# A hybrid decoder layer on eight cores: differential heads in rounds of two steps

### What does this kernel compute?

```python
x = x + 0.5 * swiglu(rmsnorm(x, ffn1_norm[l]), ffn1_gate[l], ffn1_up[l], ffn1_down[l])
h = rmsnorm(x, mix_norm[l])
proj = h @ w_in[l]
dq, dk, dv, gq, gk, gv = jnp.split(proj, splits, axis=-1)
# each differential head, q1,q2,k1,k2 of 64 dims and v of 128, causal:
s = jnp.einsum('bqhcd,bkhcd->bhcqk', qblk, k).astype(jnp.float32) * scale
p = jax.nn.softmax(jnp.where(mask, s, -jnp.inf), axis=-1)
attn = p[:, :, 0] - lam * p[:, :, 1]
a_out = jnp.einsum('bhqk,bkhe->bqhe', attn.astype(v.dtype), v)
a_out = rmsnorm(a_out, subln_gain[l]) * (1.0 - lambda_init)
# b_out: eight dilated sliding-window heads, three branches each
x = x + jnp.concatenate([a_out, b_out], axis=-1) @ w_out[l]
x = x + 0.5 * swiglu(rmsnorm(x, ffn2_norm[l]), ffn2_gate[l], ffn2_up[l], ffn2_down[l])
```

### What does the change do?

The 160 differential steps of a sequence are grouped into 80 rounds of two. TensorE now runs both scores of a round, then a whole item, half an item (256 tokens), a turn or nothing, then the products of both steps of the round in front. The items' places are set anew by a table of halves. ScalarE and VectorE follow the same rounds. Dilated units stay in rounds of one step with a lag of three. The diff, cut to its core:

```diff
-FILL = fill_plan()
-
-TURN = [None] * NS
-USE_ITEM, USE_TURN, USES = {}, {}, []
...
+ROUNDS = [(_i, _i + 1) for _i in range(0, UNIT0[4], 2)] + [(_i,) for _i in range(UNIT0[4], NS)]
+NR = len(ROUNDS)
+DIL0 = UNIT0[4] // 2
+
+PRODUCTS = [ROUNDS[_r - 1] if 0 < _r < DIL0 else () for _r in range(NR)]
+PRODUCTS[DIL0], PRODUCTS[DIL0 + 1] = (UNIT0[4] - 2,), (UNIT0[4] - 1,)
+for _r in range(DIL0 + LAG, NR):
+    PRODUCTS[_r] = (ROUNDS[_r][0] - LAG,)
...
+USES = [Use("p", _k) for _k in range(PRE)]
+FILL = [[] for _ in range(NR)]
+RMS = [None] * NR
 
 
 def use_plan():
-    for k in range(PRE):
-        USE_ITEM[k] = len(USES)
-        USES.append("p")
+
     due = []
-    for i in range(NS):
-        if FILL[i] is not None:
-            USE_ITEM[FILL[i]] = len(USES)
-            USES.append("p")
-        elif due and i >= due[0][0]:
-            TURN[i] = due.pop(0)[1]
-            USE_TURN[TURN[i]] = len(USES)
-            USES.append("t")
-        if STEPS[i].kind == "A" and STEPS[i].last:
-            due.append((i + 10, 4 * STEPS[i].u + STEPS[i].qt))
+    for r, steps in enumerate(ROUNDS):
+        u = STEPS[steps[0]].u
+        if u < 4:
+            local = r - UNIT0[u] // 2
+            counts = [0, 1, 1, 1, 0, 1, 0, 0, 1, 0, 0, 1, 0, 1, 0, 1] if u == 0 else [2, 2, 2, 2, 0, 2, 0, 1, 1, 2, 0, 2, 1, 1, 1, 1, 0, 2, 2]
+            counts += [0] * (20 - len(counts))
+            h = (16 if u == 0 else 0) + sum(counts[:local])
+            if counts[local] == 1:
+                FILL[r].append(Use("p", 12 * (u + 1) + h // 2, h % 2))
+            elif counts[local] == 2:
+                FILL[r].append(Use("p", 12 * (u + 1) + h // 2))
+        elif u < NU - 1:
+            local = steps[0] - UNIT0[u]
+            order = (0, 1, 2, 3, 4, 5, 6, 7, 9, 10, 11, 12)
+            if local in order:
+                FILL[r].append(Use("p", 12 * (u + 1) + order.index(local)))
+        if due and r >= due[0][0] and not FILL[r]:
+            FILL[r].append(Use("t", due.pop(0)[1]))
+        st = STEPS[steps[-1]]
+        if st.kind == "A" and st.last:
+            tile = 4 * st.u + st.qt
+            due.append((r + (5 if r + 1 < DIL0 else 9), tile))
+            RMS[r + (3 if r + 1 < DIL0 else 5)] = tile
+        USES.extend(FILL[r])
...
-ROPE_AT = {UNIT0[0] + 20: 1}
+for _n, _w in enumerate(USES):
+    _w.n = _n
+
+ITEMS = running(_w.kind == "p" for _w in USES)
+TURNS = running(_w.kind == "t" for _w in USES)
+USE_ITEM = {_w.which: _w.n for _w in USES if _w.kind == "p"}
+USE_TURN = {_w.which: _w.n for _w in USES if _w.kind == "t"}
+
+
+
+ROPE_AT = {14: 1}
 for _u in range(1, NU - 1):
-    ROPE_AT[UNIT0[_u] + (32 if _u < 4 else 13)] = _u + 1
+    ROPE_AT[UNIT0[_u] // 2 + 16 if _u < 4 else DIL0 + UNIT0[_u] - UNIT0[4] + 12] = _u + 1
...
+        t0 = 512 * idx + 256 * (w.part or 0)
         if kind < 2:
             for dc in range(8):
-                ins = e.matmul(bank, lhsT=win[:, w, dc, :], rhs=hT[:, dc, idx * 512:(idx + 1) * 512], start=dc == 0, stop=dc == 7)
+                ins = e.matmul(bank[:, 0:w.width], lhsT=win[:, n, dc, :], rhs=hT[:, dc, t0:t0 + w.width], start=dc == 0, stop=dc == 7)
         else:
-            for b in range(4):
-                t0 = idx * 512 + b * 128
+            for b in range(w.width // 128):
                 for dc in range(8):
-                    ins = e.matmul(bank[:, b * 128:(b + 1) * 128], lhsT=hT[:, dc, t0:t0 + 128], rhs=win[:, w, dc, :],
+                    ins = e.matmul(bank[:, 128 * b:128 * b + 128], lhsT=hT[:, dc, t0 + 128 * b:t0 + 128 * b + 128], rhs=win[:, n, dc, :],
                                    start=dc == 0, stop=dc == 7)
         ins.then_inc(pe_u, 1)
...
+    def pe_values(e, s, i):
+        if STEPS[i].kind == "A":
+            pe_values_diff(e, s, i)
+        elif STEPS[i].kind != "d16":
+            pe_values_dil(e, s, i)
+
     def pe_mixer(e, s):
-        for item in range(PRE):
-            pe_item(e, s, item)
-        for i in range(NS + LAG):
-            if i < NS:
+        for w in USES[:PRE]:
+            pe_item(e, s, w)
+        for r in range(NR):
+            for i in ROUNDS[r]:
                 pe_scores(e, s, i)
-                if FILL[i] is not None:
-                    pe_item(e, s, FILL[i])
-                if TURN[i] is not None:
-                    pe_turn_tile(e, s, TURN[i])
-            if i >= LAG:
-                kind = STEPS[i - LAG].kind
-                if kind == "A":
-                    pe_values_diff(e, s, i - LAG)
-                elif kind != "d16":
-                    pe_values_dil(e, s, i - LAG)
+            for w in FILL[r]:
+                if w.kind == "p":
+                    pe_item(e, s, w)
+                else:
+                    pe_turn_tile(e, s, w)
+            for i in PRODUCTS[r]:
+                pe_values(e, s, i)
+        for i in range(NS - LAG, NS):
+            pe_values(e, s, i)
 
...
     def act_mixer(e, s):
-        for item in range(PRE):
-            act_item(e, s, item)
-        for i in range(NS + LAG + 1):
-            ends = i >= LAG + 1 and STEPS[i - LAG - 1].kind != "A" and STEPS[i - LAG - 1].last
+        for w in USES[:PRE]:
+            act_item(e, s, w)
+        for r in range(NR):
+            i = ROUNDS[r][0] - LAG - 1
+            ends = i >= UNIT0[4] and STEPS[i].last
             if ends:
-                act_den(e, s, i - LAG - 1)
-            if i < NS:
-                act_exp(e, s, i)
+                act_den(e, s, i)
+            for k in ROUNDS[r]:
+                act_exp(e, s, k)
             if ends:
-                act_rec(e, s, i - LAG - 1)
-            if i < NS and FILL[i] is not None:
-                act_item(e, s, FILL[i])
-            if i >= 6 and STEPS[i - 6].kind == "A" and STEPS[i - 6].last:
-                act_rms(e, s, 4 * STEPS[i - 6].u + STEPS[i - 6].qt)
+                act_rec(e, s, i)
+            for w in FILL[r]:
+                if w.kind == "p":
+                    act_item(e, s, w)
+            if RMS[r] is not None:
+                act_rms(e, s, RMS[r])
+        for i in range(NS - LAG - 1, NS):
+            if STEPS[i].last:
+                act_den(e, s, i)
+                act_rec(e, s, i)
 
...
         dve_rope(e, s, 0)
-        for i in range(NS + LAG + 2):
-            if 1 <= i <= NS and TURN[i - 1] is not None:
-                dve_turned(e, s, TURN[i - 1])
-            if LAG + 1 <= i < NS + LAG + 1:
-                dve_blocks(e, s, i - LAG - 1)
-            if i >= LAG + 2 and STEPS[i - LAG - 2].kind != "A" and STEPS[i - LAG - 2].last:
-                dve_div(e, s, i - LAG - 2)
-            if 1 <= i <= NS and STEPS[i - 1].masked:
-                dve_mask(e, s, i - 1)
-            if i in ROPE_AT:
-                dve_rope(e, s, ROPE_AT[i])
+        for r in range(NR):
+            if r < DIL0:
+                for i in ROUNDS[r]:
+                    if STEPS[i].masked:
+                        dve_mask(e, s, i)
+            for w in FILL[r]:
+                if w.kind == "t":
+                    dve_turned(e, s, w)
+            for i in PRODUCTS[r]:
+                dve_blocks(e, s, i)
+            if r >= DIL0:
+                i = ROUNDS[r][0]
+                if i - LAG - 1 >= UNIT0[4] and STEPS[i - LAG - 1].last:
+                    dve_div(e, s, i - LAG - 1)
+                dve_mask(e, s, i)
+            if r in ROPE_AT:
+                dve_rope(e, s, ROPE_AT[r])
+        for i in range(NS - LAG - 1, NS):
+            if STEPS[i].last:
+                dve_div(e, s, i)
```

More of the change, by code:

```diff
@@ L114 @@
 TILE_OF = running(st.last for st in STEPS)
[L117 to L130, removed]
@@ L133, with __init__ @@
-FILL = fill_plan()
-TURN = [None] * NS
-USE_ITEM, USE_TURN, USES = {}, {}, []
+ROUNDS = [(_i, _i + 1) for _i in range(0, UNIT0[4], 2)] + [(_i,) for _i in range(UNIT0[4], NS)]
[5 more added lines that the diff above has]
+    PRODUCTS[_r] = (ROUNDS[_r][0] - LAG,)
+class Use:
+    def __init__(self, kind, which, part=None):
+        self.kind, self.which, self.part = kind, which, part
+        self.width = 512 if part is None else 256
+        self.n = None
@@ L158 @@
 NUSE = len(USES)
-ITEMS = running(w == "p" for w in USES)
-TURNS = running(w == "t" for w in USES)
-ROPE_AT = {UNIT0[0] + 20: 1}
+for _n, _w in enumerate(USES):
[5 more added lines that the diff above has]
+ROPE_AT = {14: 1}
 for _u in range(1, NU - 1):
-    ROPE_AT[UNIT0[_u] + (32 if _u < 4 else 13)] = _u + 1
+    ROPE_AT[UNIT0[_u] // 2 + 16 if _u < 4 else DIL0 + UNIT0[_u] - UNIT0[4] + 12] = _u + 1
 def build_nc():
@@ L315, in wait_taken @@
     def wait_taken(e, s, n):
-        if USES[n] == "p":
+        if USES[n].kind == "p":
             e.wait_ge(act_pj, s * ITEMS[NUSE] + ITEMS[n + 1])
@@ L608, in pe_ffn_body, with pe_item, pe_turn_tile @@
                     pe_y_block(e, f, g, b)
-    def pe_item(e, s, item):
-        u, k = divmod(item, 12)
+    def pe_item(e, s, w):
+        u, k = divmod(w.which, 12)
         kind, idx = divmod(k, 4)
[L614 to L617, removed]
```

(62 more changed lines are left out.)

### Where does the old version spend its time?

The page is one execution under the profiler, slowest core; times in us unless marked ns, Lnnn a source line. Parts: engine busy times, 40 slices in busy tenths (PEclk is TensorE's granted clock), DMA queues, the critical chain, the costliest instruction groups (busy, mean ns, idle before and its releaser), DMA issues.

```text
span 3022.6 us, 54473 instructions; the slowest of 8 cores (3011.6 to 3022.6 us)
## 1 busy us (share of the span) xinstructions
PE 2843.6 (94%) x19216; PEld 1427.8 (47%) x19216; DVE 1286.2 (43%) x2331; ACT 1093.7 (36%) x1726; POOL 289.7 (10%) x364
## 2 busy tenths in 40 slices
PE   4899999889999999999998999999889989999999
PEld 2444444555555444444443444445555454444444
DVE  2443344354443523444354543253544345433335
ACT  3111114577656621111370111166676555111114
POOL 0111010010100011111110011100111010111100
PEclk8899999999999999999998999999999999999999
DMA  7333332211234343323457333501223142333332
GB/s 160 46 43 40 38 34 30 57 23 26 47 60 110 47 67 35 42 32 41 69 177 171 40 39 42 56 29 33 29 29 61 57 104 27 40 42 43 43 36 112
DMA packets 296770, 170.47 MB, mean 56 GB/s; under 512 B 258240, under 2 KB 262464, under 8 KB 296512
## 3 DMA queue, kind: packets, MB, share of 16 engines
q0 software_dynamic: 247936, 86.00, 26.1%
q1 hardware_dynamic: 48576, 81.00, 8.4%
HBM read 215.19 MB, written 25.17 MB: 80 GB/s over the span
## 4 chain that ended last, share of the span: by engine, by line
PE 83%; DVE 5%; issue 4%; DMA 4%; ACT 3%; DVEq 0%; SPq 0%; POOL 0%; ACTq 0%; POOLq 0%
PE pall L559 20%; PE pall L565 19%; PE pall L580 19%; PE pall L630 7%; PE pall L768 4%; PE pall L689 4%; PE pall L635 3%; DMA U<-ffn_up 2%; PE pall L661 2%; PE pall L667 2%; PE pall L717 1%; PE pall L541 1%; ACT U L911 1%; DVE junk L1177 1%; DVE U L1182 1%
## 5 line engine op out<-in xcount | busy, mean ns | idle before, releaser
L879 ACT ACTIVATE U<-pall 128x512 f32<-128x512 f32 x352 | 210.5, 599 | 1417.1 <-PE pall L559 1416.9
L559 PE MATMUL pall<-hT,U 128*128 128x512 bf16 x2816 | 679.0, 385 | 21.1 <-DMA U<-ffn_gate 12.0
L565 PE MATMUL pall<-hT,U 128*128 128x512 bf16 x2816 | 673.1, 382 | 7.6 <-DMA U<-ffn_up 7.5
L1033 DVE TENSOR_TENSOR U<-U,pall 128x512 bf16<-128x512 f32 x352 | 241.9, 688 | 993.1 <-PE pall L565 953.3
L580 PE MATMUL pall<-U 128*128 128x512 bf16 x2816 | 619.0, 380 | 0.0
L1024 DVE SCALAR_TENSOR_TENSOR x_sb<-pall,x_sb 128x512 f32<-128x512 f32 x640 | 440.0, 691 | 119.1 <-DVE x_sb L1024 71.4
L911 ACT ACTIVATE U<-pall 128x1024 bf16<-128x1024 f32 (+1 forms) x472 | 422.8, 933 | 146.7 <-PE pall L667 76.9
L559 PEld LDWEIGHTS pall<-hT,U 128*128 128x128 bf16 x2816 | 277.7, 99 | 362.2 <-issue 38.4
L565 PEld LDWEIGHTS pall<-hT,U 128*128 128x128 bf16 x2816 | 277.3, 99 | 348.7 <-issue 22.9
L580 PEld LDWEIGHTS pall<-U 128*128 128x128 bf16 x2816 | 274.3, 98 | 323.9 <-issue 2.3
L1148 DVE TENSOR_TENSOR U<-U,maskb 128x1024 bf16<-128x1024 bf16 (+1 forms) x280 | 143.2, 515 | 280.7 <-ACT U L911 280.6
(11 more groups left out here) (82 smaller groups left out, 1691.3 us busy)
## 6 DMA issues: line engine op xcount, KB each, us to landing
U<-ffn_gate POOLq DMA_DIRECT2D x88, 256.0 KB, 4.4
U<-ffn_up POOLq DMA_DIRECT2D x88, 256.0 KB, 6.2
U<-ffn_down POOLq DMA_DIRECT2D x88, 256.0 KB, 6.5
x_sb<-x SPq DMA_DIRECT2D x32, 512.0 KB, 11.2
y<-U SPq DMA_DIRECT2D x32, 512.0 KB, 3.2
U<-w_in POOLq DMA_DIRECT2D x48, 256.0 KB, 6.2
U<-U SPq DMA_DIRECT2D x128, 64.0 KB, 2.0
x_sb<-v_turn SPq DMA_DIRECT2D x16, 512.0 KB, 4.7
```

The source lines that it names most:

```text
L559: ins = e.matmul(pb[k], lhsT=wg_r[:, c % 3, dc, :], rhs=hT[:, dc, ts], start=dc == 0, stop=dc == 7)
L565: ins = e.matmul(pb[2 + k], lhsT=wu_r[:, c % 3, dc, :], rhs=hT[:, dc, ts], start=dc == 0, stop=dc == 7)
L879: e.activation(out=sg[:, k, :], in_=pb[k], func=AF.Silu).then_inc(act_silu, 1)
L1033: e.tensor_tensor(out=aT[:, c % 8, tq * 512:(tq + 1) * 512], in0=sg[:, k, :], in1=pb[2 + k], op=ALU.mult).then_inc(dve_aT, 1)
```

### What were the times without the change?

| | before |
|---|---|
| time, median of 3 runs (lowest, highest) | 3465.25 us (3019.97, 3482.26) |
| the profiled execution's own time | 3024.76 us |
| its span, slowest core | 3022.6 us |
| spans of the 8 cores | 3011.6 to 3022.6 us |
| mean granted TensorE clock | 0.980 to 0.982 |
| PE, PEld, DVE, ACT, POOL busy | 94%, 47%, 43%, 36%, 10% |
| chain that ended last: PE, DVE, issue, DMA, ACT | 83%, 5%, 4%, 4%, 3% |

### What was predicted before the run?

TensorE was taken to pace the differential heads at 1.5 us a step. Net 2.5 us for six heads plus 6 us for two first heads gave 27 us less: 2992 us against 3019.97, range 2965 to 3015.

### What happened to the run time?

Run time stayed within half a per cent, up by 0.17%.

Over 21 runs of each, the changed kernel took 1.0017 times the time of the kernel before, 95% interval 1.0010 to 1.0025: some 5 us more, where 27 us less were forecast. All ratios and medians here leave out executions in which one die ran at a lower clock than the other, as in the 3465.25 us at the head of this document. The medians are 3024.88 us before and 3029.5 us after; the profiled execution took 3028.9 us.

What follows compares the result with a forecast made beforehand.

Steps and rivals of the forecast that it cites:

- Halved changes: In the differential heads, half the changeovers between 64-row scores and 128-row products go, at about 0.1 us each: 4 us a head less.
- The waits of scores for ScalarE shrink: In the differential heads, half items fill rounds otherwise at ScalarE's pace of 1.02 us an exp; the 4.8 us of waits shrink.
- Half items as cover add 2 us a head at tile ends: Two of a head's four tiles have only half an item covering VectorE's combination, about 0.85 us less: 2 us a head more.
- The first head gains 6 us: The first head of each sequence has few items and gains more from paired exps, about 6 us each.
- The strongest counter-case: Tile-end combinations hold TensorE 2 us longer at each of 32 tiles, changeovers cost nothing real: about 3084 us; slower 0.04.
- the account of one head: One differential head: 7 + 15 + 22 + 1 us of work, 8 us of changes, about 6 us of waits, 5.6 by the profile.
- the two kinds of wait that the forecast names: TensorE's waits in the profile before: products for VectorE's combination at tile ends, 12.8 us; scores for ScalarE, 4.8 us.

### Why was the prediction wrong?

The forecast was 27 us less, 2992 us; measured were 3029.5 us, 5 us more than before. The changes between score and product work were halved as forecast. **They paid for almost nothing because TensorE waited about as much longer as it had less to do. In heads 1 to 3, 4.4 us less of changes left 0.5 to 1.0 us a head: about half of what is missing went into scores that wait for ScalarE's exps (2.4 us a head in place of 1.0), the rest into what else the change moved, the tile ends among it. In head 0, the first of each sequence, the waits for exps and at the tile ends grew by more than the changes gave: it is 2.6 us longer at full clock, which comes with the rest of the change and not with the pairing, and a lower clock makes it 3.9 us on average.**

**Halved changes: right in cause and size.** Two steps' scores and products, without an item, hold TensorE 1.54 us in place of 1.76 us. At 0.11 us each, 40 changes fewer are 4.4 us a head; the forecast said 4 us. The Trainium skill, page "TensorEngine Tiling (Array Packing)", section "Key Properties", says that changing the tiling mode drains TensorE; by the 0.1 us between a 64-row score and a 128-row product the trace agrees.

**"The waits of scores for ScalarE shrink": wrong, they doubled. This is the first step that failed.** The profile before gave 4.8 us of such waits from 600 to 830 us, which is most of four heads, and the forecast held that half items would fill the short rounds and shrink them. The changed kernel has 10.2 us there. In head 1, the changed kernel (core 5, 2122.7 to 2182.1 us) waits:

```profile
PE pall L708 <- DVE U L1215: 4.2, 4, 1.3
PE pall L680 <- ACT U L935: 2.4, 6, 0.5
PE pall L650 <- DVE U L1151: 1.2, 2, 0.7
```

The kernel before (core 7, 2113.4 to 2173.8 us) waits:

```profile
PE pall L689 <- DVE U L1182: 3.6, 4, 1.0
PE pall L661 <- ACT U L911: 1.0, 3, 0.5
PE pall L644 <- ACT U L945: 0.8, 3, 0.3
PE pall L630 <- DVE U L1118: 0.7, 1, 0.7
```

A step's two scores need a pair of PSUM banks, and there are only two pairs. When a round issues two pairs at once, the second needs the bank of the exp just in front, so ScalarE must have finished all it had; in a round without an item TensorE arrives too early, stands, and has no products left that it could do meanwhile. In the one-step order it does products between one pair and the next. A listed wait is also shorter than the time lost, since it starts only at the modelled end of the matmul in front. Going by the starts instead (an estimate: work by the spacing of matmuls of one kind, 0.11 us a change, waits as what remains), head 1 is 60.4 us = 44.5 of work + 8.8 of changes + 7.1 of waits before, and 59.4 = 44.7 + 4.4 + 10.3 after: 4.4 us less of changes, 3.2 us more of waits. With exps over half the columns in both kernels, which takes the exp waits away, the changed one took 0.9933 and the other 0.9995 times the time of the whole kernel before, and the changed one led by 2.8, 2.4 and 2.6 us in heads 1 to 3 and not by 0.9, 1.0 and 0.5 us. So exps ate 1.9, 1.4 and 2.1 us of each, about half of the 3.4 to 3.9 us that were missing. A second run fits: with the two steps of a round done one after the other on all three engines, and the items left in their new places, the kernel took 1.0069 times the time of the kernel before, scores waited 0.2 us a head for exps, and heads 1 to 3 took 62.1 to 62.2 us. So pairing brought 2.4 to 2.8 us of its 4.4 us, and the rest of the change (new places of the items, half items, products two steps behind their scores in that run and not three) cost 1.7 to 1.9 us a head against the kernel before, which was not taken apart further. The forecast had no term for that but the 2 us at tile ends.

**"Half items as cover add 2 us a head at tile ends": right sign, too large.** Products waited 3.6 us for VectorE's combination in head 1 before and 4.2 us after. With the two sums of squares moved out of that chain in both kernels, both got some 16 to 27 us faster, and the lead in heads 1 to 3 rose by 0.5 to 0.7 us; that is the part of tile ends. Of what is missing in a head, about 1 us is left beside exps and tile ends and was not taken apart; 0.5 us of it fits the items that now wait for a turned tile to be read (1.2 us against 0.7 us, though turns wait less).

**"The first head gains 6 us": wrong, it lost 3 us. This is the second step that failed.** Head 0 has a third of the items, and there TensorE's own work is about 30 us of 47 (an estimate by the spacing of its matmuls), while ScalarE's exps and copies take 37 us in either kernel. The forecast held that pairing would pack the exps closer. Instead the waits on both sides grew. At a granted clock of 1.00 the head took 46.6 us before (core 7) and 49.3 us after (core 5), and TensorE waited there, before:

```profile
PE pall L661 <- ACT U L911: 4.0, 9, 1.3
PE pall L689 <- DVE U L1182: 2.8, 3, 1.1
```

and changed:

```profile
PE pall L680 <- ACT U L935: 6.7, 13, 1.3
PE pall L708 <- DVE U L1215: 4.0, 4, 1.3
```

Scores wait 2.7 us longer for exps, and products 1.2 us longer at the tile ends. With exps over half the columns the kernel before took 45.9 us and the changed one 45.8 us in this head at the same clock of 0.96, where with whole exps the changed one was 2.6 us longer; so the loss hangs on the length of the exps here too. Timeline of the kernel before at the second tile end of head 0 (core 7):

```profile
2084.89 1.95 PE L635 MATMUL pall<-U,hT 128*128 128x128 bf16 x32 [0.24 <-DVE U L1118]
...
2088.00 0.27 PE L689 MATMUL pall<-U 128*128 128x129 bf16 x2 [0.82 <-DVE U L1182]
2088.20 0.39 PE L661 MATMUL pall<-U 64*128 64x512 bf16 x2
...
2088.75 1.94 ACT L911 ACTIVATE U<-pall 128x1024 bf16<-128x1024 f32 x2 [1.24 <-PE pall L661]
```

and of the changed kernel at the same tile end (core 5):

```profile
2089.04 0.40 PE L663 MATMUL pall<-ident,U 128*128 128x128 bf16 x4
...
2094.09 0.74 PE L708 MATMUL pall<-U 128*128 128x129 bf16 x10 [1.34 <-DVE U L1215]
2094.76 0.61 PE L680 MATMUL pall<-U 64*128 64x512 bf16 x4
...
2095.31 1.94 ACT L935 ACTIVATE U<-pall 128x1024 bf16<-128x1024 f32 x2 [2.49 <-PE pall L680]
```

Two things differ. Once VectorE lets go, the order before runs two products and then scores; the new one runs ten, and the scores that would feed ScalarE wait behind them: 0.67 in place of 0.20 us. And the order before has a whole item (32 matmuls, 1.95 us) ahead of the products that wait; the new one has only a turn, 0.40 us, one round earlier and then nothing. By the two tables of places, the kernel before has a whole item at each of the three tile ends inside head 0, the changed one half an item, nothing and half an item. At these three ScalarE stood idle for 1.31, 1.24 and 1.48 us before, and for 1.74, 2.49 and 2.11 us after: 2.3 us more, where the head at full clock is 2.7 us longer. ScalarE is busy for 37 of the 47 to 49 us, so it can hardly make up what it loses there.

The ten products are not the main cause. With the two steps of a round unpaired, and the items in their new places, only two products stand there, and ScalarE is idle for longer still. The same tile end in that kernel (core 1):

```profile
2085.15 0.27 PE L708 MATMUL pall<-U 128*128 128x129 bf16 x2 [1.34 <-DVE U L1219]
...
2086.12 1.02 ACT L938 ACTIVATE U<-pall 128x1024 bf16<-128x1024 f32 x1 [3.35 <-PE pall L680]
```

It idles 1.97, 3.35 and 2.67 us at the three tile ends, and the head takes 50.9 us at a granted clock of 0.97, where the changed kernel takes 50.5 us at 0.97 and the kernel before 47.9 us at 0.96. So pairing gave head 0 next to nothing, and the 2.6 to 3 us come from what both share: the thinner cover at the tile ends, and products that stand closer behind their scores (three steps before, three and two in the changed kernel, two in the unpaired one). Which of the two, no run took apart. The forecast had counted thinner cover for the other heads, 2 us each, but not for this one.

**The clock: not in the forecast, and a third of what head 0 lost on average.** Windows over head 0; columns are the stretch, its us, busy time (count) of PE, PEld, DVE, ACT, POOL, granted clock, DMA share and GB/s. Before, core 7 and core 1:

```profile
2066.80:2113.40 46.60, 39.48 (x481) 26.81 (x480) 23.58 (x84) 36.86 (x51) 3.32 (x3) 1.00 0.07 17
...
581.30:629.20 47.90, 41.11 (x483) 28.13 (x482) 23.60 (x84) 37.05 (x51) 3.32 (x3) 0.96 0.07 17
```

Changed, core 5 and core 0:

```profile
2073.50:2122.80 49.30, 37.67 (x489) 27.00 (x490) 23.11 (x85) 37.10 (x55) 3.49 (x3) 1.00 0.06 16
...
578.10:631.10 53.00, 41.55 (x489) 29.89 (x488) 23.20 (x85) 37.36 (x55) 3.59 (x3) 0.90 0.07 15
```

At a granted clock of 1.00 the changed head 0 is 2.7 us longer, which is the order and its waits alone. TensorE's clock has two levels, 2.4 and 1.2 GHz, and in most heads 0 it fell to the lower one for a while. Before, eleven of sixteen heads had a granted clock of 0.96 and took 47.8 to 48.2 us; none was lower. Changed, seven of sixteen had 0.90 and took 52.8 to 53.1 us. The second fall is new. The changed kernel (core 0), the stretch ahead of it and the fall itself:

```profile
585.00:598.50 13.50, 10.14 (x131) 7.28 (x130) 7.98 (x34) 10.24 (x17) 1.04 (x1) 0.99 0.07 15
598.50:606.00 7.50, 6.00 (x51) 4.64 (x51) 1.55 (x9) 3.15 (x6) 0.65 (x1) 0.54 0.01 3
```

The kernel before at the same place in its head (core 1):

```profile
588.50:601.50 13.00, 11.23 (x136) 7.51 (x135) 8.45 (x35) 10.55 (x15) 1.03 (x1) 1.00 0.06 15
601.50:609.00 7.50, 6.06 (x78) 4.16 (x75) 6.70 (x17) 5.18 (x9) 1.24 (x1) 1.00 0.01 3
```

TensorE was busy for 10.14 of 13.50 us ahead of the fall, against 11.23 of 13.00 us where there was none. The mean over all sixteen is 47.5 us before and 51.4 us after, 3.9 us more, of which 2.6 us are there at full clock and 1.3 us are the clock's. The Trainium skill, page "TensorE: Matmul & The Clock Gate", section "HAM oscillation — how this bites in real kernels", tells of a matmul loop that waits so long for its next slice that every turn starts at the lower clock again. That the clock falls more than once in the head with the most waits agrees; but here the longest listed wait of TensorE was 1.5 us, and none was for a transfer.

**The sum.** On average over the cores the four heads went from 228.5 to 230.0 us a sequence, 3 us more for two: head 0 3.9 us more, heads 1 to 3 0.9, 0.9 and 0.6 us less, where the forecast had 6 us less and 2.5 us less. The remaining 2 us of the 5 us were not traced to one place; the metric takes the slowest core, and the four heads spread over 227.1 to 232.5 us after and 227.2 to 229.3 us before, but the slowest core of the profiled execution (core 5, 228.8 and 227.5 us) was not one with long heads. The strongest counter-case named, two more microseconds at every tile end, pointed at a place that did cost more (products waited 1.2 us longer over the tile ends of head 0 and about 0.5 us in each other head), but was far too large. Two small slips in the account of one head changed nothing: twelve items of 1.75 us are 21 us, not 22; and the two kinds of wait that the forecast names (12.8 and 4.8 us) come to 4.4 us a head, not 5.6.

### What carries over to other kernels?

Joining two steps to save an engine's changes between kinds of work also doubles what must be free at once. With only two buffers between producer and consumer, as here, look in the trace at the steps that have no filler work: if the producer reaches the second buffer before the consumer is done, the saved changes turn into waits. Look also at what covers a late wait: here whole items stood ahead of the products that wait at each tile end, and a new table of places that halved or dropped them is the likeliest reason, not an isolated one, why the first head got longer. When two kernels are compared by a part of them, compare parts that ran at the same granted clock: the medians of head 0 said that short exps left its loss as it was, and at the same clock the loss was gone. And a stage is best split by who sets its pace before one factor is applied to all of it: three heads and the fourth went opposite ways here.

### What did the runs show of the hardware that was not expected?

- A change between 64-row scores and 128-row products cost about 0.11 us at full clock (1.76 against 1.54 us for two steps with four and with two changes): 80 of them were 8.8 us of a head of 60.4 us.
- The clock fell in the middle of head 0 although no listed wait of TensorE there was longer than 1.5 us: the granted clock of the head was 0.90 over 53 us in seven of sixteen heads of the changed kernel, and 0.96 over 48 us in eleven of sixteen before. With half exps in the changed kernel, where score waits in that head are about 1 us, it was still 0.93 in thirteen of sixteen.
- Exps of half the width, 29 against 42 us of ScalarE's time in a head, did not move heads 1 to 3 of the kernel before at all (60.4, 60.4 and 60.2 us with them; 60.3, 60.4 and 60.2 us without).
